# Moving the decode columns' set-up later, and another form and order for the gated last stage, in an eight-core hybrid-layer kernel

### Which function is being tuned?

```python
h = _rmsnorm(x, g_mix)                       # combined projection, mLSTM heads, attention with ALiBi and sinks
x = x + jnp.concatenate([h_m, o_a], axis=-1) @ w_out
x = x + jnp.square(jax.nn.relu(_rmsnorm(x, g_mlp) @ w_up)) @ w_down
x = x + jax.nn.sigmoid(_rmsnorm(x, g_ple) @ w_ple_gate) * (p @ w_ple_proj)   # "gate" and "embedding" products
y = _rmsnorm(x, g_final)
```

### Which lines change?

Three things change. The eight small VectorE instructions that make the decode unit's slopes and sinks leave the place ahead of the first attention unit and stand behind the seventh; the four small loads of the decode distances are issued after three larger ones, under a semaphore of their own. The sigmoid, three ScalarE passes (Exp, Ln, Exp) before, becomes Exp and Copy with bias 1 on ScalarE and a reciprocal on VectorE. The gate products are no longer staggered (six of eight chunks of four products, the norm, then the rest): after six embedding products comes the norm, then eight whole gate products in sequence, then the last two embedding products, from a half slab loaded again. The last scaling is split anew: GpSimd multiplies every chunk by its gain as it is made, and VectorE multiplies by the norm's factor in three parts, each stored as it is ready.

```diff
-O_OUT, O_UP, O_DOWN, O_PROJ, O_GATE = 0, 8, 40, 48, 56
+O_OUT, O_UP, O_DOWN, O_PROJ, O_GATE, O_LATE = 0, 8, 40, 48, 54, 62
-STAGGERED = [O_OUT, O_UP, O_GATE]
+STAGGERED = [O_OUT, O_UP]
-Y_POOL = (0, 1)
-Y_ORDER = (2, 0, 4, 6)
+Y_PARTS = ((0, 4), (4, 6), (6, 8))
...
+        if o == O_GATE:
+            plan += [("norm", 1)]
         plan += [("prod", n) for n in group]
-        takes = [("take", n) for n in group]
+        takes = [("take", n) for n in group if n < O_LATE]
...
-            plan += takes + split_to(SLABS if o >= O_GATE - 1 else min(SLABS, last + AHEAD + 1))
+            plan += takes + split_to(SLABS + (o >= O_GATE + 2) if o >= O_GATE - 1 else min(SLABS, last + AHEAD + 1))
...
     (GpSimd, behind each square of the last stage)
+                if e >= 2 * KC:
+                    pool.tensor_scalar(x_now[:, e % KC, :], x_now[:, e % KC, :], gains[:, 3, e % KC:e % KC + 1], None, ALU.mult).then_inc(y_gained, 1)
...
     (ScalarE)
                     act.activation(t, t, ACT.Exp, scale=-1.0).then_inc(gate_s, 1)
-                    act.wait_ge(gate_s, 3 * i + 1)
-                    act.activation(t, t, ACT.Ln, bias=1.0).then_inc(gate_s, 1)
-                    act.wait_ge(gate_s, 3 * i + 2)
-                    act.activation(g, t, ACT.Exp, scale=-1.0).then_inc(gate_s, 1)
+                    act.wait_ge(gate_s, 2 * i + 1)
+                    act.activation(t, t, ACT.Copy, bias=1.0).then_inc(gate_s, 1)
...
     (VectorE, attention)
                     if u == 0:
                         dve.wait_ge(late_in, 16 * N_LATE)
                         dve.wait_ge(att_in, 16 * N_ATT)
-                        dve.reduce_sum(dec_head[:], ident[0:DECR, 0:DECR].rearrange("p (j q) -> p j q", j=GRP), AX.X).then_inc(dec_made, 1)
...
-                        dve.tensor_scalar(dec_slope[:, 1:2], dec_slope[:, 0:1], head_slope(GRP) / head_slope(0), None, ALU.mult).then_inc(dec_made, 1)
                     if u == U_DEC:
                         dve.wait_ge(dec_made, 3 + GRP)
+                        dve.wait_ge(att_dec_in, 16 * GRP)
...
+                    if u == U_DEC - 2:
+                        (the same instructions)
...
     (VectorE, gate)
                     dve.tensor_tensor(t_row[i % 2][:], ps, rs_now[:], ALU.mult).then_inc(gate_t, 1)
                     for back in [i - 1] * (i > 0) + [i] * (i == KC - 1):
                         g = u_full[back % 2][:]
-                        dve.wait_ge(gate_s, 3 * (back + 1))
-                        dve.wait_ge(ple_made, KC)
-                        dve.tensor_tensor(g, g, ple[:, back, :], ALU.mult).then_inc(gated, 1)
-                        dve.wait_ge(gated, back + 1)
+                        dve.wait_ge(gate_s, 2 * (back + 1))
+                        if back >= 2:
+                            dve.wait_ge(x_new, normed(O_GATE + back - 2) + 1)
+                        dve.reciprocal(g, t_row[back % 2][:]).then_inc(gated, 1)
+                        dve.wait_ge(gated, 2 * back + 1)
+                        if back < PROJ_EARLY:
+                            dve.wait_ge(ple_made, back + 1)
+                            embedded = ple[:, back, :]
+                        else:
+                            late = O_LATE + back - PROJ_EARLY
+                            dve.wait_ge(prod_ps, late + 1)
+                            embedded = prod_bank[late % 4][:, 0:MT]
+                        dve.tensor_tensor(g, g, embedded, ALU.mult).then_inc(gated, 1)
+                        dve.wait_ge(gated, 2 * back + 2)
                         dve.tensor_tensor(x_now[:, back, :], x_now[:, back, :], g, ALU.add).then_inc(x_new, 1)
             elif step == "y":
                 dve.wait_ge(norm_rs, 3)
-                for c in range(len(Y_POOL), KC):
-                    dve.scalar_tensor_tensor(x_now[:, c, :], x_now[:, c, :], gains[:, 3, c:c + 1], rs_now[:], ALU.mult, ALU.mult).then_inc(y_made, 1)
+                for first, last in Y_PARTS:
+                    dve.wait_ge(y_gained, last)
+                    dve.tensor_tensor(x_now[:, first:last, :], x_now[:, first:last, :], rs_now[:].unsqueeze(1).to_broadcast([P, last - first, MT]), ALU.mult).then_inc(y_made, 1)
```

More of the change, by code:

```diff
@@ L162, in rows_of, with is_proj, is_gate @@
     return DEC if t == T_DEC else P
-O_OUT, O_UP, O_DOWN, O_PROJ, O_GATE = 0, 8, 40, 48, 56
+O_OUT, O_UP, O_DOWN, O_PROJ, O_GATE, O_LATE = 0, 8, 40, 48, 54, 62
 N_PROD = 64
+PROJ_EARLY = O_GATE - O_PROJ
+S_LATE, HALF = SLABS, KC * P // 2
+def is_proj(o):
+    return O_PROJ <= o < O_GATE or o >= O_LATE
+def is_gate(o):
+    return O_GATE <= o < O_LATE
 def slabs_of(o):
@@ L177, in slabs_of @@
     first = N_OUT + N_UP + N_DOWN
+    if o >= O_LATE:
+        return [S_LATE]
     return [first + (o - O_PROJ) // 4] if o < O_GATE else [first + N_PROJ + o - O_GATE]
-STAGGERED = [O_OUT, O_UP, O_GATE]
+STAGGERED = [O_OUT, O_UP]
 def chunks_of(step, o):
-    if O_PROJ <= o < O_GATE:
+    if is_proj(o):
         return [0, 1]
@@ L269, in split_to @@
         for n in range(split_slabs, upto):
-            steps += [("hi", n + 1)] * (n + 1 < SLABS) + [("lo", n)]
+            steps += [("hi", n)] * (n == S_LATE) + [("hi", n + 1)] * (n + 1 < SLABS) + [("lo", n)]
         split_slabs = max(split_slabs, upto)
@@ L448, in program @@
     warm_made = sem("warm_made")
-    x_side_in, att_in = sems("x_side_in0 x_side_in1"), sem("att_in")
+    x_side_in, att_in, att_dec_in = sems("x_side_in0 x_side_in1"), sem("att_in"), sem("att_dec_in")
     const_in, gains_in, late_in, causal_in, x_res_in, p_in, wg_in = sems("const_in gains_in late_in causal_in x_res_in p_in wg_in")
@@ L471, in program @@
     norm_ps, norm_rs, up_relu, u_hi_made, u_full_made, u_lo_made = sems("norm_ps norm_rs up_relu u_hi_made u_full_made u_lo_made")
-    gate_t, gate_s, gated, ple_made, p_hi_made, p_lo_made, y_made, y_pool, y_gained = sems("gate_t gate_s gated ple_made p_hi_made p_lo_made y_made y_pool y_gained")
+    gate_t, gate_s, gated, ple_made, p_hi_made, p_lo_made, y_made, y_gained = sems("gate_t gate_s gated ple_made p_hi_made p_lo_made y_made y_gained")
     eps_made, ms_sb, head_rs, norm_sb, bc_hi_made, bc_lo_made = sems("eps_made ms_sb head_rs norm_sb bc_hi_made bc_lo_made")
-    N_CONST, N_LATE, N_ATT = 3, 6, 7
+    N_CONST, N_LATE, N_ATT = 3, 6, 3
     prod_bank = [bank[0], bank[1], bank[6], bank[7]]
@@ L679, in _ @@
             sp.dma_start(dst, src).then_inc(att_in, 16)
-        for j in range(GRP):
-            sp.dma_start(negdist_dec[j * DECQ:(j + 1) * DECQ, :], a["negdist_dec"]).then_inc(att_in, 16)
         load_x(X_SIDE + 2)
@@ L684, in _ @@
         load_group(GROUP_QM + 1)
+        for j in range(GRP):
+            sp.dma_start(negdist_dec[j * DECQ:(j + 1) * DECQ, :], a["negdist_dec"]).then_inc(att_dec_in, 16)
         sp.dma_start(o["dec_k"], a["cache_k"][DEC:WINDOW, :]).then_inc(kept_out, 16)
@@ L707, in load_slab @@
             slab_free(sp, s - RING)
+            if s == S_LATE:
+                sp.dma_start(slab_raw[s % RING][:, 0:HALF], a["slabs"][N_OUT + N_UP + N_DOWN + N_PROJ - 1][:, HALF:]).then_inc(slab_in[s % RING], 16)
+                return
             sp.dma_start(slab_raw[s % RING][:], a["slabs"][s]).then_inc(slab_in[s % RING], 16)
@@ L726, in _ @@
         sp.dma_start(p_raw[:], a["p_main"]).then_inc(p_in, 16)
-        for s in range(RING, SLABS):
+        for s in range(RING, SLABS + 1):
             load_slab(s)
[L729 to L734, removed]
+        for k, (first, last) in enumerate(Y_PARTS):
+            sp.wait_ge(y_made, k + 1)
+            sp.dma_start(o["y"][:, first:last, :], x_now[:, first:last, :]).then_inc(y_out, 16)
         sp.wait_ge(kept_out, 16 * 4)
         sp.wait_ge(state_out, 16 * 4)
-        sp.wait_ge(y_out, 16 * KC // 2)
+        sp.wait_ge(y_out, 16 * len(Y_PARTS))
     @block.gpsimd
@@ L751, in _ @@
                     pool.tensor_tensor(at[:, to:to + many, :], at[:, to:to + many, :], at[:, add:add + many, :], ALU.add).then_inc(x_summed, 1)
-            elif step == "take" and not O_UP <= n < O_DOWN and not O_PROJ <= n < O_GATE:
+            elif step == "take" and not O_UP <= n < O_DOWN and not is_proj(n):
                 e = normed(n)
@@ L785, in _ @@
                 pool.tensor_tensor(u_full[i % 2][:], t_row[i % 2][:], t_row[i % 2][:], ALU.mult).then_inc(u_full_made, 1)
[L786 to L792, removed]
     @block.scalar
@@ L984, in _ @@
                 act.wait_ge(slab_in[n % RING], 16 * (n // RING + 1))
-                act.activation(slab_hi[n % RING][:], slab_raw[n % RING][:], ACT.Copy).then_inc(slab_hi_made, 1)
+                w = HALF if n == S_LATE else KC * P
+                act.activation(slab_hi[n % RING][:, 0:w], slab_raw[n % RING][:, 0:w], ACT.Copy).then_inc(slab_hi_made, 1)
             elif step == "take":
@@ L990, in _ @@
                     act.activation(u_hi[:, i, :], t_row[i % 2][:], ACT.Square).then_inc(u_hi_made, 1)
-                elif O_GATE <= n:
+                elif is_gate(n):
                     i = n - O_GATE
```

(35 more changed lines are left out.)

### Where does the old version spend its time?

The page is one execution under the profiler, slowest core; times in us unless marked ns, Lnnn a source line. Parts: engine busy times, 40 slices in busy tenths (PEclk is TensorE's granted clock), DMA queues, the critical chain, the costliest instruction groups (busy, mean ns, idle before and its releaser), DMA issues.

```text
span 590.1 us, 10002 instructions; the slowest of 8 cores (585.0 to 590.1 us)
## 1 busy us (share of the span) xinstructions
PE 570.7 (97%) x3902; PEld 511.3 (87%) x3902; DVE 360.5 (61%) x711; ACT 273.2 (46%) x529; POOL 110.2 (19%) x116
## 2 busy tenths in 40 slices
PE   6999979999999999999999999999999999999994
PEld 4678977878787878889779799999999999999994
DVE  3577477766777676535243459599887454454464
ACT  3756543343452434222155647465555444444663
POOL 0402030404040303000002334132222000010013
PEclk9899989899999999999899999999999999999998
DMA  7940553020202020201206507465555656556501
GB/s 189 310 173 2 162 152 91 1 73 1 73 2 73 0 73 1 73 1 73 97 2 187 191 23 280 146 213 182 184 181 189 188 182 181 181 183 184 169 1 72
DMA packets 25726, 69.90 MB, mean 118 GB/s; under 512 B 3800, under 2 KB 10636, under 8 KB 24784
## 3 DMA queue, kind: packets, MB, share of 16 engines
q1 hardware_dynamic: 25680, 69.27, 37.2%
HBM read 67.50 MB, written 1.86 MB: 118 GB/s over the span
## 4 chain that ended last, share of the span: by engine, by line
PE 91%; DVE 3%; DMA 3%; issue 1%; ACT 1%; SPq 0%; DVEq 0%; ACTq 0%
PE bank L102 26%; PE bank L104 25%; PE bank L103 25%; PE state_sums L1169 3%; PE bank L1084 2%; PE bank L1085 2%; DMA slab_raw<-slabs 1%; DMA kv_raw<-w_kv 1%; PE bank L1069 1%; PE bank L1230 1%; PE bank L1297 1%; PE bank L1241 1%; PE bank L1045 1%; PE bank L1136 1%; PE state_sums L1097 1%
## 5 line engine op out<-in xcount | busy, mean ns | idle before, releaser
L1675 DVE TENSOR_TENSOR slab_lo<-slab_raw,slab_hi 128x1024 fp32r<-128x1024 f32 x76 | 104.9, 1396 | 16.9 <-ACT slab_hi L985 16.9
L985 ACT ACTIVATE slab_hi<-slab_raw 128x1024 fp32r<-128x1024 f32 x82 | 85.3, 1054 | 51.1 <-DMA slab_raw<-slabs 51.1
L102 PE MATMUL bank<-kv_hi,x_hi 128*128 128x512 f32 x256 | 107.2, 419 | 1.0 <-DVE kv_lo L1408 1.0
L104 PE MATMUL bank<-kv_hi,x_lo 128*128 128x512 f32 x256 | 103.2, 403 | 0.0
L103 PE MATMUL bank<-kv_lo,x_hi 128*128 128x512 f32 x256 | 103.1, 403 | 0.0
L102 PE MATMUL bank<-h_hi,slab_hi 128*128 128x260 f32 x320 | 90.6, 283 | 0.6 <-DVE h_lo L1692 0.6
L104 PE MATMUL bank<-h_hi,slab_lo 128*128 128x260 f32 x320 | 90.3, 282 | 0.0
L103 PE MATMUL bank<-h_lo,slab_hi 128*128 128x260 f32 x320 | 90.2, 282 | 0.0
L104 PE MATMUL bank<-u_hi,slab_lo 128*128 128x260 f32 x256 | 72.3, 283 | 0.0
L102 PE MATMUL bank<-u_hi,slab_hi 128*128 128x260 f32 x256 | 72.3, 282 | 0.0
L103 PE MATMUL bank<-u_lo,slab_hi 128*128 128x260 f32 x256 | 72.1, 282 | 0.0
(11 more groups left out here) (352 smaller groups left out, 1071.7 us busy)
## 6 DMA issues: line engine op xcount, KB each, us to landing
slab_raw<-slabs SPq DMA_DIRECT2D x82, 512.0 KB, 4.7
group_raw<-w_group SPq DMA_DIRECT2D x6, 1024.0 KB, 8.1
x_raw<-x_pre SPq DMA_DIRECT2D x12, 512.0 KB, 6.4
kv_raw<-w_kv SPq DMA_DIRECT2D x8, 512.0 KB, 12.7
x_raw_main<-x_main SPq DMA_DIRECT2D x2, 520.0 KB, 17.1
x_raw<-x_main SPq DMA_DIRECT2D x2, 520.0 KB, 5.7
x_now<-x_main SPq DMA_DIRECT2D x1, 1040.0 KB, 11.1
y<-x_now SPq DMA_DIRECT2D x4, 260.0 KB, 2.4
```

The costliest lines, as they stand in the source:

```text
L102: pe.matmul(out, w_hi, x_hi, start=first, stop=False)
L104: return pe.matmul(out, w_lo, x_hi, start=False, stop=last)
L985: act.activation(slab_hi[n % RING][:], slab_raw[n % RING][:], ACT.Copy).then_inc(slab_hi_made, 1)
L1675: dve.tensor_tensor(slab_lo[n % RING][:], slab_raw[n % RING][:], slab_hi[n % RING][:], ALU.subtract).then_inc(slab_lo_made, 1)
```

### How fast was the old version?

| what | us |
|---|---|
| profiled execution, device time | 591.91 |
| its span (slowest of 8 cores, which lie at 585.0 to 590.1) | 590.1 |
| PE busy | 570.7 (97%) |
| DVE busy | 360.5 (61%) |
| ACT busy | 273.2 (46%) |
| POOL busy | 110.2 (19%) |
| PE busy within 80.00 to 83.10 us | 0.00 |
| PE busy within 578.80 to 582.80 us | 3.74 |
| PE busy within 582.80 to 590.10 us | 0.00 |

### Faster or slower?

New time over old: 1.0037, so close to no change.

The changed kernel takes 594.21 us (median of 6 runs, 593.84 to 595.8); the kernel before took 592.52 us beside it (6 runs). The ratio is 1.0037, with a 95% interval of 1.0022 to 1.0052, so the change costs 1.3 to 3.1 us. The ratios leave out the runs in which the cores of one die had a lower granted clock (one of the six of the kernel before, 613.91 us), the medians include them. The profiled execution took 595.8 us and its span is 594.0 us (cores from 587.6 to 594.0).

The account below looks back on a forecast made before the run. TensorE, 97% busy, was taken as the bound, so only its waits and tail could pay: 3.2 us gained early, about 5.5 lost in the tail, 2.3 us slower, some 594.5 us. Predicted 594.3 us, range 586.5 to 598.

Parts of the forecast that it names:

- the early wait: Before the gate products of line 1084: moving the decode columns brings VectorE's score read about 2.2 us sooner.
- a loss of 5.5 in the last stage: Tail after TensorE's last product: last gate 6.7 us late, last scaling 1 us back, about 5.5 us lost.
- its own two marks, 588 and 581.5 us: Last stage: VectorE's eight gates end near 588 us, against 581.5 us in the kernel before.
- its 2.3 us: Whole kernel: the sum of early gain and tail loss makes it 2.3 us slower, some 594.5 us.
- The clock behind that wait: The 5 us behind the early wait: a wait of about 1 us may not lower the granted clock, about 1 us more.
- the later dip of the clock: At 99 to 107 us: the dip may shift and pay up to 3 us more.
- The size of the reciprocal: Last stage, VectorE: at 8 to 9 ns an element, 260 take about 2.3 us; each gate then about 3.4 us.
- The lateness of the last gate: Last stage: VectorE begins near 560 us, 5 us sooner, but its eight gates end near 588 us, 6.7 us late.
- The last scaling: End of the kernel: scaling in three parts takes some 2.5 us for 3.44, 1 us back.
- The forecast's other way: Last stage: reciprocal costs 0.43 us like any pass, VectorE keeps up, tail gains 1.3 us, about 588 us.

### Why was the prediction right, and where its steps missed?

The change makes the kernel slower because of the eight reciprocals on VectorE, 1.77 us each. With everything else of the change in place and the sigmoid in three ScalarE passes the kernel took 588.58 us, 0.9958 of the kernel before; with the reciprocals it takes 594.21, 1.0037 of it. With the reciprocals alone put into the kernel before it took 599.82 us, 1.0151 of it. The forecast was 594.3 us, a little slower, by a gain of 3.2 us at the early wait and a loss of 5.5 in the last stage. (Its sum is loose: it calls the last gate 6.7 us late where its own two marks, 588 and 581.5 us, give the 6.5 that its 5.5 needs, and its 2.3 us are added to no stated base; its working ends at 594.5, its forecast is 594.3.)

- *The early wait.* The forecast read TensorE's 3.20 us wait ahead of the gate matmuls as one for the scores, held back by eight small VectorE instructions, and expected about 2.2 us from moving them. Right: the wait fell to 0.99 us, 2.3 less on the mean of the cores, and moving those instructions alone, with the loads in their old order, gave 1.3 to 3.8 us (589.07 us for 591.81).
- *The clock behind that wait.* The forecast expected it not to fall any more, worth about 1 us. The first half was right, the second failed. The granted clock stays at 1.00 (2.4 GHz) where it had been 0.63 to 0.67, and with the move alone the work behind the wait takes 14.2 us for 16.0. But VectorE's chain of small instructions did not become faster with it, and TensorE's next wait for that chain grew from 0.7 us to 1.3 to 1.8, which leaves 0.9 us. The clock falls behind that wait as well, and at the last down sum, 464.3 us behind the gate matmuls for 464.4, nothing that can be told from scatter is left (463.7 in the changed kernel; kernels with the same code there differ by 0.6). So the later dip of the clock, at 99 to 107 us, for which the forecast allowed up to 3 us, paid nothing either.
- *The size of the reciprocal.* The forecast drew it from two tiny instructions, 11 ns for one more element, took 8 to 9 ns without a row that gives them, and came to 2.3 us. The kind was right, the size too large: 1768 ns, which is 6.2 ns for each element over the 166 ns of the two-element one ((1768 - 166) / 258). A gate costs VectorE 2.95 us, not 3.4. The Trainium skill ("VectorE: DVE Perf Modes", "First, the fixed hardware budget") says that a reciprocal is an iterative divide with a repeat count of 8.
- *The lateness of the last gate.* Forecast 6.5 us (or 6.7), measured 5.5 (37.9 less 32.4 us behind the last down sum), or 5.3 without the one core whose slabs came late. The mechanism was read rightly: 2.95 us a gate leaves no slack against 2.88 us of TensorE work, and VectorE begins about 5 us sooner than before (11.4 us behind the last down sum for 16.3). That the number came so near is partly luck. Eight gates of 2.95 us in place of 3.4 should take 3.6 us off the forecast. On the slowest core VectorE's eight gates took 26.2 us for the forecast's 28, only 1.8 less, and they began 0.5 us later than it said, which leaves 5.2. The forecast had put two things at nothing: VectorE waits 1.0 us for ScalarE's part of the half slab, which stands in ScalarE's queue behind a square that needs VectorE's second sum; and some 0.8 us goes at the first gate, where VectorE does two scalings and waits 0.6 us for ScalarE ahead of its first reciprocal.
- *The last scaling.* Forecast 1 us back from VectorE's 3.44 becoming 2.5. VectorE's time did become 2.46, but from its start to the end of the span it is 6.0 us for 6.1. This step failed because the stores, and not VectorE, set the end. Both kernels write 1.07 MB, mostly at 350 to 400 GB/s and for 2.7 to 2.8 us, and the first part is issued 1.3 to 1.4 us behind the scaling's start in either; VectorE is done 3.4 us ahead of the end of the changed kernel and 2.9 ahead of that of the one before. This is read from the traces; no run changed the stores alone.
- *A term that was left out.* TensorE idles for 4.9 of the 8.6 us between its last product and the last matmul of the norm, the granted clock falls to 0.50 (1.2 GHz), and that matmul takes 1.24 us for 0.71. That 0.5 us stood in no term; it came with the reciprocals alone as well. The Trainium skill ("TensorE: Matmul & The Clock Gate", Part 1) says that the throttled state is the default and activity releases it. The trace agrees as far as the fall goes: the extra matmuls ahead of the norm run at 1.00, and the clock falls to 0.66 and then 0.50 behind them, with 0.71 us of work in 3.30 us.

The two parts missed by about 1 us and 0.4 us, in both cases on the side of more loss than forecast: 2.3 us of gain for 3.2, and 5.9 us of loss for 5.5. Within the last stage a reciprocal that was taken too long (3.6 us) hid what the first gate and the half slab cost (1.8), a later start (0.5), the scaling that gave nothing (0.9) and the clock that fell (0.5). So what the forecast said of the reciprocals is confirmed in kind, and the nearness of its total is in good part luck. The forecast's other way, a reciprocal as cheap as any pass and 588 us, did not come true; but with three ScalarE passes VectorE kept up, and the last stage then gained 0.7 us over the kernel before, not the 1.3 that it named, in a kernel of 588.58 us.

Open: these figures are averages over the cores of one execution, and the cores differ by some us in when their first loads come, so differences under about 1 us between kernels are not settled by them.

### What carries over to other kernels?

A pass that moves from one engine to another must be priced on the engine that receives it, against the time per tile of the engine that sets the pace: here three passes left VectorE about 1.6 us free in each 2.88 us of TensorE work (between two gates of the kernel before it waited 1.64 us for TensorE), and a 1.77 us reciprocal used more than that. Tiny set-up instructions are worth moving when another engine waits behind them in the queue, however short they are; read what follows them, since the next wait on the same chain takes part of the gain. When a pass changes engines, look also at what each engine's fixed sequence puts ahead of the work that another waits for. And before making a last pass shorter, look whether the stores behind it, and not the pass, set the end.

### What was not expected of the hardware?

- A reciprocal of 128x260 float32 on VectorE took 1768 ns, 4.2 times the 420 ns of a product of that shape from PSUM; at two elements it took 166 ns, where other passes of two elements took 161 to 323 ns.
- The stores of the result ran mostly at 350 to 400 GB/s from one core for 2.7 to 2.8 us, whether they were issued as four parts or as three.
- A matmul pair of 260 columns behind the idle stretches took 1.24 us at a granted clock of 0.50, where the same one took 0.71 us at 1.00, on the path that sets the end.
- The clock does not fall behind every wait of a length: with TensorE's early wait at 3.1 to 3.3 us the granted clock stayed at 1.00 on one core of eight in the changed kernel with the eight small instructions put back, and on two with the reciprocals alone, and fell on the others.
